# Contracting attention and the merges of the inverse over 128 rows, without the products between merges

## What was changed

Products that contracted over 24, 32, 64 or 96 rows now contract over all 128 partitions; in the added rows at least one of the two operands is zero. The turning of the probabilities (66 rows) stays as it is. For that the tiles get 128 partitions, the one tile `merge_mx` becomes `seen_2` and `seen_3`, and GpSimd writes more zeros, partly in another order with new waits. The 12 products of `keep_warm` are gone, and with them a wait for `prob_ready`.

```diff
-            ident_r = sb(mixing, "ident_r", [TP, OWN], F32R)
+            ident_r = sb(mixing, "ident_r", [P, OWN], F32R)
-            x_t_blocks = sb(mixing, "x_t_blocks", [TP, 2, SYSTEMS, TB])
-            inv = sb(mixing, "inv", [2 * TB, 2, SYSTEMS, 2 * TB])
-            merge_mx = sb(mixing, "merge_mx", [TP, 2, SYSTEMS // 2 * 2 * TB])
+            x_t_blocks = sb(mixing, "x_t_blocks", [P, 2, SYSTEMS, TB])
+            inv = sb(mixing, "inv", [P, 2, SYSTEMS, 2 * TB])
+            seen_3 = sb(mixing, "seen_3", [P, 2, MERGE * 2 * TB])
-                prob_t = sb(attention, "prob_t", [TP, 2, NT * OWN + OWN_PAD])
+                prob_t = sb(attention, "prob_t", [P, 2, NT * OWN + OWN_PAD])
+                seen_2 = sb(attention, "seen_2", [P, 2, MERGE * TB])
-        v_tok = v_mem[0:TP, :].rearrange("p (t c) -> p t c", t=NT)
+        v_tok = v_mem[:].rearrange("p (t c) -> p t c", t=NT)
-        mask_r = n_hl[0:TP, :]
+        mask_r = n_hl[:]
# GpSimd
-            nc.gpsimd.memset(v_tok[64:TP, :, :], 0.0).then_inc(sem("pool_start"), 1)
+            nc.gpsimd.memset(v_tok[64:P, :, :], 0.0).then_inc(sem("pool_start"), 1)
...
+            nc.gpsimd.memset(m_mem[2 * TB:P, :], 0.0).then_inc(sem("pool_start"), 1)
+            pool.wait_ge(sem("pool_start"), 4)
...
             pool.wait_ge(sem("kv_done"), len(KV))
-            nc.gpsimd.memset(inv[0:TB, :, :, TB:], 0.0).then_inc(sem("inv_zeroed"), 1)
+            nc.gpsimd.memset(inv[:, 0, :, :], 0.0).then_inc(sem("inv_zeroed"), 1)
             pool.wait_ge(sem("inv_zeroed"), 1)
-            nc.gpsimd.memset(inv_t_wide[:], 0.0).then_inc(sem("inv_zeroed"), 1)
-            pool.dma_start(x_own[:], x_t[:, :, O0:]).then_inc(sem("x_own"), 16)
-
+            nc.gpsimd.memset(x_t_blocks[TP:P, :, :, :], 0.0).then_inc(sem("inv_zeroed"), 1)
             pool.wait_ge(sem("inv_zeroed"), 2)
             pool.wait_ge(sem("tri_stored"), 32)
+            nc.gpsimd.memset(seen_2[:], 0.0).then_inc(sem("inv_zeroed"), 1)
...
+            nc.gpsimd.memset(inv_t_wide[:], 0.0).then_inc(sem("inv_zeroed"), 1)
...
+            nc.gpsimd.memset(inv[:, 1, :, :], 0.0).then_inc(sem("inv_zeroed"), 1)
...
+            nc.gpsimd.memset(seen_3[:], 0.0).then_inc(sem("inv_zeroed"), 1)
+            pool.dma_start(x_own[:], x_t[:, :, O0:]).then_inc(sem("x_own"), 16)
...
-            for buf in (k_d, resid, u_new, v_b):
+            for buf in (resid, u_new, k_d, v_b):
+                if buf is k_d:
+                    pool.wait_ge(sem("change_second"), len(MERGES))
# TensorE
-                    mm = nc.tensor.matmul(ps[B1, 4 + n % 2, i * TB:(i + 1) * TB], m_t[B0, half, c, j, B1], inv[B0, half, q, B0],
-                                          start=True, stop=True)
+                    mm = nc.tensor.matmul(ps[B1, 4 + n % 2, i * TB:(i + 1) * TB], m_all[:, half, c, j, B1],
+                                          inv[:, half, q, B0], start=True, stop=True)
...
-                    nc.tensor.matmul(ps[B0, 6 + n % 2, at], merge_mx[B1, n % 2, at], x_t_blocks[B1, half, q, :],
+                    nc.tensor.matmul(ps[B0, 6 + n % 2, at], seen_2[:, n % 2, at], x_t_blocks[:, half, q, :],
                                      start=True, stop=True)
-                    mm = nc.tensor.matmul(ps[B1, 6 + n % 2, at], x_t_blocks[B1, half, q, :], merge_mx[B1, n % 2, at],
+                    mm = nc.tensor.matmul(ps[B1, 6 + n % 2, at], x_t_blocks[:, half, q, :], seen_2[:, n % 2, at],
                                           start=True, stop=True)
...
-                    mm = nc.tensor.matmul(ps[B2, 4 + n % 2 * 2 + bank, at * 2 * TB:(at + 1) * 2 * TB], m_t[B01, half, c, j, B2],
-                                          inv[B01, half, q, :], start=True, stop=True)
+                    mm = nc.tensor.matmul(ps[B2, 4 + n % 2 * 2 + bank, at * 2 * TB:(at + 1) * 2 * TB], m_all[:, half, c, j, B2],
+                                          inv[:, half, q, :], start=True, stop=True)
...
-                                          merge_mx[B2, n % 2, i * 2 * TB:(i + 1) * 2 * TB],
-                                          x_t_blocks[B2, half, q, 0:TB_LAST], start=True, stop=True)
+                                          seen_3[:, n % 2, i * 2 * TB:(i + 1) * 2 * TB],
+                                          x_t_blocks[:, half, q, 0:TB_LAST], start=True, stop=True)
...
-            def keep_warm(count, at):
-                for _ in range(count):
-                    nc.tensor.matmul(at, sel_r[:, 0, :], nf_hl[:, 0:at.shape[-1]], start=True, stop=True)
...
-                    if stage is merge_third:
-                        if half:
-                            pe.wait_ge(sem("prob_ready"), FOX_HEADS)
-                        keep_warm(3, ps[:, 0, 0:HL] if half else beside_fox)
...
-                    if stage is merge_third:
-                        keep_warm(3, ps[:, 0, 0:HL] if half else beside_fox)
# ScalarE
-                nc.scalar.copy(ident_r[:], const("ident", TP, OWN)).then_inc(sem("mask_r"), 1)
+                nc.scalar.copy(ident_r[:], const("ident", P, OWN)).then_inc(sem("mask_r"), 1)
...
-                        act.wait_ge(sem("inv_zeroed"), 2)
+                        act.wait_ge(sem("inv_zeroed"), 4)
# VectorE
-                dve.wait_ge(sem("inv_zeroed"), 2)
+                dve.wait_ge(sem("inv_zeroed"), 5 if half else 1)
...
+                if n == 0:
+                    dve.wait_ge(sem("inv_zeroed"), 3)
...
+                if n == 0:
+                    dve.wait_ge(sem("inv_zeroed"), 6)
```

More of the change, by code:

```diff
@@ L354, in build_trunk @@
         f_sum, nf_sum = (m_mem[0:R_GRP, i * L:(i + 1) * L] for i in (5, 6))
-        m_t = m_mem[0:T, :].rearrange("p (h c j t) -> p h c j t", h=2, c=NT, j=HH)
+        m_all = m_mem[:].rearrange("p (h c j t) -> p h c j t", h=2, c=NT, j=HH)
+        m_t = m_all[0:T]
         UNIT_PLACES = [ring[:, i, :] for i in range(RING)] + [v_mem[:, :], m_mem[:, :]]
@@ L616, in _ @@
             pool.wait_ge(sem("kv_done"), len(KV))
-            nc.gpsimd.memset(inv[0:TB, :, :, TB:], 0.0).then_inc(sem("inv_zeroed"), 1)
+            nc.gpsimd.memset(inv[:, 0, :, :], 0.0).then_inc(sem("inv_zeroed"), 1)
             pool.wait_ge(sem("inv_zeroed"), 1)
-            nc.gpsimd.memset(inv_t_wide[:], 0.0).then_inc(sem("inv_zeroed"), 1)
-            pool.dma_start(x_own[:], x_t[:, :, O0:]).then_inc(sem("x_own"), 16)
+            nc.gpsimd.memset(x_t_blocks[TP:P, :, :, :], 0.0).then_inc(sem("inv_zeroed"), 1)
             pool.wait_ge(sem("inv_zeroed"), 2)
             pool.wait_ge(sem("tri_stored"), 32)
+            nc.gpsimd.memset(seen_2[:], 0.0).then_inc(sem("inv_zeroed"), 1)
+            pool.wait_ge(sem("inv_zeroed"), 3)
+            nc.gpsimd.memset(inv_t_wide[:], 0.0).then_inc(sem("inv_zeroed"), 1)
+            pool.wait_ge(sem("inv_zeroed"), 4)
+            nc.gpsimd.memset(inv[:, 1, :, :], 0.0).then_inc(sem("inv_zeroed"), 1)
+            pool.wait_ge(sem("inv_zeroed"), 5)
+            nc.gpsimd.memset(seen_3[:], 0.0).then_inc(sem("inv_zeroed"), 1)
+            pool.dma_start(x_own[:], x_t[:, :, O0:]).then_inc(sem("x_own"), 16)
+            pool.wait_ge(sem("inv_zeroed"), 6)
             pool.wait_ge(sem("woven"), 2 * HEADS)
-            for buf in (k_d, resid, u_new, v_b):
+            for buf in (resid, u_new, k_d, v_b):
+                if buf is k_d:
+                    pool.wait_ge(sem("change_second"), len(MERGES))
                 if buf is v_b:
@@ L854, in merge_second @@
                 pe.wait_ge(sem("mx_second"), n + 1)
+                if n == 0:
+                    pe.wait_ge(sem("inv_zeroed"), 2)
                 if n >= HALF_MERGES:
@@ L887, in _ @@
                             for stage in (seen_by_second, merge_second, seen_by_third, merge_third)]
-            def keep_warm(count, at):
-                for _ in range(count):
-                    nc.tensor.matmul(at, sel_r[:, 0, :], nf_hl[:, 0:at.shape[-1]], start=True, stop=True)
-            beside_fox = ps[:, 3, FOX_BLOCKS * OWN + OWN_PAD:512]
             for n in range(FOX_HEADS + 3):
@@ L1702, in take_solved @@
             def take_solved(half):
-                blocks = x_t_blocks[:, half, :, :]
+                blocks = x_t_blocks[0:TP, half, :, :]
                 dve.wait_ge(sem(f"x_t_loaded{half}"), 16 * TBLOCKS)
@@ L1717, in take_second @@
                     dve.wait_ge(sem("change_second"), n - 1)
-                nc.vector.tensor_copy(merge_mx[B1, n % 2, 0:MERGE * TB], ps[B1, 4 + n % 2, 0:MERGE * TB]
-                                      ).then_inc(sem("mx_second"), 1)
+                if n == 0:
+                    dve.wait_ge(sem("inv_zeroed"), 3)
+                nc.vector.tensor_copy(seen_2[B1, n % 2, :], ps[B1, 4 + n % 2, 0:MERGE * TB]).then_inc(sem("mx_second"), 1)
             def second_inverse(n):
@@ L1730, in take_third @@
                     dve.wait_ge(sem("change_third"), n - 1)
+                if n == 0:
+                    dve.wait_ge(sem("inv_zeroed"), 6)
```

(2 more changed lines are left out.)

## The program it belongs to

```python
# attention, per head
s = q @ k.T * scale + F[q] - F[k]
p = softmax(where(mask, s, -1e30)); out = p @ v
# gated delta rule, chunks of C tokens (any C gives the same result; the kernel takes 88)
M = (kb @ k.T) * decay_strict
A = M + eye(C)                       # lower triangular, unit diagonal
u_hat = solve(A, v * beta); w = solve(A, kb * exp(G))
for each chunk: U = u - w @ S; o = qg @ S + aqk @ U; S = S * g + kd.T @ U
```

## Baseline

| | us |
|---|---|
| time, median of 3 runs | 534.09 (531.45 to 535.15) |
| the profiled execution's span, slowest core (core 1) | 531.7 |
| spans of all cores | 512.9 to 531.7 |
| PE busy | 500.9 (94%) |
| DVE busy | 280.6 (53%) |
| ACT busy | 170.7 (32%) |
| POOL busy | 146.3 (28%) |

### Profiler output for the unedited kernel

One profiled execution on the slowest core, in us unless ns is written; L12 is line 12 of the kernel. 1 busy time (PEld: TensorE's weight loads), 2 busy tenths in 40 slices (PEclk: granted clock), 3 DMA queues, 4 the chain that ended last, 5 costly groups with the idle time before them and its releaser, 6 DMA issues.

```text
span 531.7 us, 10153 instructions; the slowest of 8 cores (512.9 to 531.7 us)
## 1 busy us (share of the span) xinstructions
PE 500.9 (94%) x4280; PEld 476.9 (90%) x4280; DVE 280.6 (53%) x503; ACT 170.7 (32%) x289; POOL 146.3 (28%) x171
## 2 busy tenths in 40 slices
PE   0799999999998999999989999999999999999996
PEld 0589999999997999999977888899999989999984
DVE  3873696585435153345564334289643323337893
ACT  4453544353433523232223223111123020005470
POOL 3533131212289686999460000000000000000000
PEclk9999999999998999999996568699999999999999
DMA  8906344544544346543572000160079996898860
GB/s 246 332 8 163 102 133 120 159 118 117 121 112 108 120 125 195 166 147 95 181 147 79 1 2 2 46 233 1 2 247 340 340 316 261 287 294 269 304 233 20
DMA packets 32186, 83.63 MB, mean 157 GB/s; under 512 B 12091, under 2 KB 12091, under 8 KB 32141
## 3 DMA queue, kind: packets, MB, share of 16 engines
q1 hardware_dynamic: 25904, 79.96, 47.8%
q10 hardware_dynamic: 5693, 1.15, 1.2%
q0 software_dynamic: 544, 1.87, 1.1%
HBM read 81.62 MB, written 1.36 MB: 156 GB/s over the span
## 4 chain that ended last, share of the span: by engine, by line
PE 84%; DVE 8%; ACT 3%; DMA 2%; issue 1%; ACTq 1%; SPq 0%; DVEq 0%
PE ps L638 23%; PE ps L1062 13%; PE ps L694 10%; PE ps L999 7%; PE ps L828 3%; PE ps L926 2%; DMA x_in<-in_x_t 2%; PE ps L953 2%; PE ps L1085 2%; PE ps L809 2%; PE ps L1087 2%; PE ps L881 2%; PE ps L966 2%; PE ps L937 2%; PE ps L872 2%; DVE h L1453 1%
## 5 line engine op out<-in xcount | busy, mean ns | idle before, releaser
L638 PE MATMUL ps<-h_hi,w_hi 128*128 128x268 f32 (+1 forms) x384 | 83.1, 298 | 0.5 <-DVE conv_out L1559 0.3
L587 POOL TENSOR_TENSOR w_lo<-ring,w_hi 128x1024 fp32r<-128x1024 f32 x24 | 57.9, 2415 | 84.9 <-ACT w_hi L1110 84.3
L638 PE MATMUL ps<-h_lo,w_hi 128*128 128x268 f32 (+1 forms) x384 | 79.1, 288 | 0.0
L638 PE MATMUL ps<-h_hi,w_lo 128*128 128x268 f32 (+1 forms) x384 | 79.0, 287 | 0.0
L694 PE MATMUL ps<-h_own,ring 128*128 128x66 f32 (+1 forms) x576 | 68.2, 272 | 0.0
L694 PEld LDWEIGHTS ps<-h_own,ring 128*128 128x128 f32 x576 | 67.4, 192 | 0.0
L638 PEld LDWEIGHTS ps<-h_hi,w_hi 128*128 128x128 f32 x384 | 60.6, 191 | 1.0 <-issue 0.4
L638 PEld LDWEIGHTS ps<-h_lo,w_hi 128*128 128x128 f32 x384 | 60.6, 191 | 0.0
L638 PEld LDWEIGHTS ps<-h_hi,w_lo 128*128 128x128 f32 x384 | 60.5, 190 | 0.0
L1559 DVE SCALAR_TENSOR_TENSOR conv_out<-ps,prm,conv_out 128x528 f32<-128x528 f32 x48 | 36.8, 767 | 35.2 <-ACT conv_out L1172 34.1
L1062 PE MATMUL ps<-h_n,late 128*128 128x96 f32 x256 | 28.9, 275 | 0.0
(11 more groups left out here) (304 smaller groups left out, 956.7 us busy)
## 6 DMA issues: line engine op xcount, KB each, us to landing
ring<-in_w_units SPq DMA_DIRECT2D x86, 512.0 KB, 5.7
late<-in_w_units SPq DMA_DIRECT2D x8, 2048.0 KB, 10.3
m_mem<-in_w_units SPq DMA_DIRECT2D x4, 2048.0 KB, 10.5
v_mem<-in_w_units SPq DMA_DIRECT2D x4, 1536.0 KB, 8.6
x_in<-in_x_t SPq DMA_DIRECT2D x4, 528.0 KB, 7.9
x_t_blocks<-tri_solved SPq DMA_DIRECT2D x6, 96.0 KB, 3.4
sel_raw<-in_selects POOLq DMA_DIRECT2D x1, 512.0 KB, 10.5
small_raw<-in_w_small SPq DMA_DIRECT2D x1, 384.0 KB, 11.8
```

The costliest lines, as they stand in the source:

```text
L587: nc.gpsimd.tensor_tensor(w_lo[:, u % 2, :], ring[:, slot, :], w_hi[:, u % 2, :].bitcast(F32), ALU.subtract).then_inc(sem("w_lo"), 1)
L638: mm = nc.tensor.matmul(out[:, half, :], a(s, k), x[:, k, HALO - halo + half * HL:HALO + (half + 1) * HL], start=start and n == 0, stop=st ...
```

## Forecast, written ahead of the run

TensorE was taken to bound 285 to 340 us, lacking clock. Span 531.7 less 25.5 (full clock) and 2.2 (idle products), plus 3 (pairs) and 6 (remaining clock loss), gave 513; 2.4 from span to time made 515 us, range 507 to 530.

## Measured

Faster: a run takes 3.9% less time than it did.

The kernel after takes 511.51 us (median of 4 runs, 510.58 to 512.5); the kernel before took 534.62 us in the same comparison (median of 4, 531.45 to 535.27). The ratio is 0.9607, with a 95% interval of 0.9514 to 0.9699: faster. The profiled execution took 510.58 us, its slowest core (core 6) spans 508.7 us.

The account below looks back on a forecast made before the run.

Parts of the forecast that it names:

- the cores' difference: Core 1 against core 7: 25.5 us against 6.2 us lost to the clock, 19.3 us apart, about their spans' 18.8 us.
- which products lower the clock: Clock falls where products over 24 to 96 rows dominate; products over 128 rows should hold it for most of attention.
- the gain of full clock throughout: Over the profiled span of 531.7 us, full clock everywhere was to save 25.5 us, leaving 506.2.
- the idle products: The 12 products without a reader, 0.56 us per three at full clock; removing them was to save 2.2 us.
- the pairs of merge_second: Two products of each system in merge_second, side by side before, may run one after the other: 3 us more.
- 6 us of clock loss that would stay: Some clock loss stays, as on core 7, while short merges stand alone at the end: 6 us.
- The rival: Clock follows streamed columns and output width, not rows contracted; merges stay thin, 315 to 335 us falls to half clock: 542 us.

## Afterwards

### Why the prediction was right

It forecast 515 us, 507 to 530; measured were 511.51 us, against 534.62 us before. That full clock through the merges brings the gain was right; that the number came so close owes something to luck, as errors in both directions cancelled. The main cause of the gain is that TensorE keeps its full clock through the merges, because their products contract over all 128 rows. With the merges alone back over 24, 32 and 64 rows the new kernel took 535.76 us (521.21 to 543.46 over its executions), with a granted clock of 0.50 for 60 us on one core while TensorE was busy without a gap. The clock fell on all eight cores there. With merges over 128 rows it stayed at 1.00 from 275 to 325 us on all eight.

**Right: TensorE's clock, not its work, was the cores' difference.** The forecast set the cores' spans beside their mean clocks (531.7 us at 0.952, 512.9 us at 0.988). After the change all cores lie between 505.8 and 508.7 us at 0.996 to 1.000.

**Half right: which products lower the clock.** The prediction put it on products over 24 to 96 rows. The merges (24 to 64 rows) are the cause; 96-row products, beside merges over 128 rows, are not. With the mask product and the weighted values again over 96 rows the kernel took 512.09 us, 0.1% above the new one. The kernel before spoke against the 96 rows already: from 345 to 380 us half of the products of its recurrence contract over 96 rows, and the full clock was granted. A window of that stretch, and one of the groups in it (96 rows by 128 columns; count from 305 to 400 us):

```profile
355.00:360.00 5.00, 5.00 (x48) 5.00 (x47) 4.90 (x16) 0.98 (x2) 0.00 (x0) 1.00 0.01 4
```

```profile
L966 PE MATMUL ps<-u_new,k_d 96*128 96x128 f32 x80 | 10.6, 276 | 0.0
```

**Mis-sized: full clock gives back less than the lost clock.** The sum took 531.7 x (1 - 0.952) = 25.5 us as the gain of full clock throughout. In the 70 us of attention and merges the profiled core had a mean clock of 0.66. The missing share is 0.34 x 70 = 23.8 us, so it ran twice that, 47.6 us, at the low level. But two common groups of these small products take 1.85 times as long there, not twice (2.68 against 1.45 us for twelve merge products, 2.11 against 1.14 us for six weighted values; other groups 1.6 to 2.0 times). That gives an estimate of 47.6 x (1 - 1/1.85) = 21.9 us. Add 2.2 us for the idle products and take off 0.4 us, for which TensorE now waits on a VectorE copy ahead of the recurrence: 23.7 us. The stretch shrank from 70.65 to 47.24 us, by 23.4 us.

**Right in kind: the idle products.** The 12 products without a reader were priced at 2.2 us at full clock; put back into the new kernel they cost 2.9 us (514.44 us), a wait for the last exponentials included, and raised no clock, since none was low in attention. Taking them out of the old kernel alone gained nothing: 537.98 us (532.69 to 543.01) against 532.4 us.

**Wrong: 3 us for the pairs of merge_second.** The prediction feared that the two products of a system would no longer run side by side. They still do: a group of 24 products lasts from 283.71 to 284.59 us, 0.88 us, and lasted 0.87 us at full clock before (325.36 to 326.23 us). A group of 12 single ones of the same shape takes no less, 0.88 to 0.92 us. The Trainium skill (TensorEngine Tiling (Array Packing), Available Configurations) lists, among the splits of the array that leave its 128 rows whole, four tiles of 128 rows by 32 columns. The two products of a system write different 32-partition groups of the result, and their times here agree with that.

**Mis-sized: 6 us of clock loss that would stay.** It was put at the end of the merges, where they stand alone. The slowest core keeps a clock of 1.00 there; what is left is (1 - 0.996) x 508.7 = 2.0 us, most of it far ahead of attention. This and the pairs, 7 us too much, outweigh the gain of full clock taken about 2 us too high. With these terms put right the sum is 531.7 - 25.5 + 1.9 - 2.2 + 2.0 + 0.4 = 508.3 us; the span is 508.7 us.

**The rival did not happen.** It said that the clock follows the columns that stream and the width of the output. Such a clock would not have risen with the rows, and the kernel would have taken 542 us. The products kept their columns and widths in the new kernel, and putting back their rows alone made the clock fall again.

The Trainium skill (TensorE: Matmul & The Clock Gate, Part 1) says that the array is throttled by default, that activity releases the throttle, and that how busy TensorE has been sets the gate; it gives two levels, 1.2 and 2.4 GHz. The two levels agree with the rows here, 0.50 and 1.00 of full speed. Busy time alone does not explain them: 10.00 of 10.00 us busy went with 0.50 in the kernel whose merges alone were over few rows, and with 1.00 in the new one. Nor does the idle time just ahead of the merges: from 275 to 280 us TensorE was busy 3.81 us in the kernel before and 3.79 us in the new one.

What stays open:

- How few rows are too few below 96, and beside what other products. The 64-row products were never tried without the 24-row ones, and no run tells whether the number of rows itself counts or something that goes with it.
- Whether attention's 96 rows cost something beside merges over few rows.
- Why second merges and third merges over few rows cost about 4.6 us each alone (516.08 and 516.18 us) but 9.7 to 32 us together, and what decides when the clock falls: with all merges over few rows one core was granted 1.00 through 30 us of them.

### What to carry to other kernels

Where TensorE is busy without a gap but its granted clock is low, look at how many rows its products contract over; contracting over all 128 with zeros in one operand cost TensorE no time here (1.45 us for twelve products over 64 or 128 rows), only the zeros, written in idle time of GpSimd. Read the cores side by side: when the same program spans 512.9 to 531.7 us and the mean clock follows, the clock is the thing to mend. Filler products did not hold the clock here; well-filled ones did. Where single executions scatter, compare the average over all cores too, since the slowest core magnifies a chance loss. Estimate the gain from the same group of instructions at both levels, not from the missing share of clock.

### What the runs showed of the hardware that was not expected

- Rows that hold zeros in one operand count for the clock: with the merges over 128 rows, of which 24 to 64 carry data, it stayed at 1.00; over those rows alone it fell on every core, on six of the eight to 0.50 for 5 us and more.
- 96 rows did as well as 128 beside merges over 128 (512.09 against 511.51 us).
- The loss does not add up on average: spans longer by 2.5 and 3.3 us with the second or the third merges over few rows, by 10.9 us with both.
- One program on one die, in one execution, spanned 511.1 us on one core and 541.6 us on another, with mean clocks of 0.990 and 0.930; the second core spanned 510.9 us in another execution.
